# A decoder layer on one core: slot info by one three-column product per token block, variance and mean squares by column groups and transposes

### What is the reference?

```python
# convolution branch: LayerNorm over 512 channels, then silu and a projection
u = jax.nn.silu(layer_norm(u, ln_g, ln_b))
return u @ w_proj
# recurrence branch: RMS norm over the 128 features of each of 4 heads
o = rms_norm(o, norm_g.reshape(H, Dh)) * jax.nn.sigmoid(g)
# experts: each token's gate for its four experts scales that expert's hidden activations
h = jax.nn.silu(a) * u * gates[..., None]
routed = jnp.einsum('tef,efd->td', h, w_dn)
```

### Which lines change?

`gate_tok` holds per block and pair three columns: the two experts' gates and the token number. Slot info is one product per block, with all 128 slots of a pair as weights and three columns as moving data; VectorE picks two of the three for each half. The variance and the mean squares are products with 32 equal columns of weights in four column groups, a copy out of PSUM and two transposes; the four groups of the variance are summed by a reduction. The later steps of both normalisations come a turn later, the Silus among them.

```diff
-        gate_tok = area(at + 384, TB, NE, 2)
+        gate_tok = area(at + 384, TB * NPAIR, 3).rearrange("p (b n) v -> p b n v", b=TB)
...
-                pool_e.iota(gate_tok[:, b, :, 1], [[0, NE]], base=b * P + 1, channel_multiplier=1,
+                pool_e.iota(gate_tok[:, b, :, 2], [[0, NPAIR]], base=b * P + 1, channel_multiplier=1,
...
                 branch_gate(0, m)
-                if m == 6:
+                if m == 7:
                     act.wait_ge(s_cn, 1)
                     for c in range(4):
                         ins = nc.scalar.activation(conv[:, c, :], conv[:, c, :], ACT.Silu, ...)
...
-                if m == 3:
+                if m == 2:
+                    dve.wait_ge(s_vp, 1)
+                    V.tensor_copy(cvs[:, 2 * SEQ:3 * SEQ], banks(7)[:, SEQ:2 * SEQ]).then_inc(s_vs, 1)
+                if m == 4:
                     dve.wait_ge(s_var, 1)
-                    rsqrt(crs, banks(7)[:, SEQ:SEQ + TB])
+                    link(V.tensor_reduce(crs, banks(7)[:, SEQ:2 * SEQ].rearrange("p (b c r) -> p b c r", b=TB, c=4)[:, :, :, 0],
+                                         AX.X, ALU.add))
+                    rsqrt(crs, crs)
                     diagonals(cvs[:, 0:SEQ], crs, TB).then_inc(s_cdg, 1)
-                if m == 5:
+                if m == 6:
                     dve.wait_ge(s_csp, 1)
                     V.tensor_tensor(conv, conv, over_blocks(banks(7)[:, SEQ:2 * SEQ]), ALU.mult).then_inc(s_cn, 1)
...
                 merge(1, m)
-                if m == 2:
+                if m == 1:
+                    dve.wait_ge(s_mp, 1)
+                    V.tensor_copy(ls[:, 0:SEQ], banks(2)[:, 0:SEQ]).then_inc(s_msb, 1)
+                if m == 3:
                     dve.wait_ge(s_ms, 1)
-                    rsqrt(rrs, banks(2)[:, 0:8])
+                    rsqrt(rrs.rearrange("p (h b) -> p h b", h=NH_R),
+                          banks(2)[:, SEQ:2 * SEQ].rearrange("p (b h r) -> p h b r", b=TB, h=NH_R)[:, :, :, 0])
                     diagonals(ls, rrs, 8).then_inc(s_rdg, 1)
-                if m == 4:
+                if m == 5:
                     dve.wait_ge(s_rsp, 1)
...
-                V.tensor_copy(slot_info[:, p % 2, :], banks(2)[:, 0:2]).then_inc(s_si, 1)
+                V.tensor_copy(slot_info[0:CAP, p % 2, :], banks(2)[0:CAP, 0:3:2])
+                V.tensor_copy(slot_info[CAP:2 * CAP, p % 2, :], banks(2)[CAP:2 * CAP, 1:3]).then_inc(s_si, 1)
...
                 if m == 2:
                     pe.wait_ge(s_sqr, 1)
+                    for c in range(4):
+                        ins = T.matmul(banks(7)[NE * c:NE * (c + 1), SEQ:2 * SEQ], mean_w[:, 0:NE], conv_sq[:, c, :], start=True, stop=True)
+                    ins.then_inc(s_vp, 1)
+                if m == 3:
+                    pe.wait_ge(s_vs, 1)
                     for b in range(TB):
-                        for c in range(4):
-                            ins = T.matmul(banks(7)[:, SEQ + b:SEQ + b + 1], conv_sq[:, c, b * P:(b + 1) * P], mean_w[:, 0:1],
-                                           start=(c == 0), stop=(c == 3))
+                        ins = T.transpose(banks(7)[:, SEQ + b * P:SEQ + (b + 1) * P], cvs[:, 2 * SEQ + b * P:2 * SEQ + (b + 1) * P], ident)
                     ins.then_inc(s_var, 1)
-                if m == 4:
+                if m == 5:
                     pe.wait_ge(s_cdg, 1)
...
                     pe.wait_ge(s_osq, 1)
-                    for n in range(8):
-                        ins = T.matmul(banks(2)[:, n:n + 1], fz[:, n * P:(n + 1) * P], mean_o[:, 0:1], start=True, stop=True)
+                    for hh in range(NH_R):
+                        ins = T.matmul(banks(2)[NE * hh:NE * (hh + 1), 0:SEQ], mean_o[:, 0:NE], hd(fz, hh), start=True, stop=True)
+                    ins.then_inc(s_mp, 1)
+                if m == 2:
+                    pe.wait_ge(s_msb, 1)
+                    for b in range(TB):
+                        ins = T.transpose(banks(2)[:, SEQ + b * P:SEQ + (b + 1) * P], ls[:, b * P:(b + 1) * P], ident)
                     ins.then_inc(s_ms, 1)
-                if m == 3:
+                if m == 4:
                     pe.wait_ge(s_rdg, 1)
...
                 for b in range(TB):
-                    for e in range(2):
-                        ins = T.matmul(banks(2)[e * CAP:(e + 1) * CAP, 0:2], window[p % 2][:, b, e * CAP:(e + 1) * CAP],
-                                       gate_tok[:, b, 2 * p + e, :], start=(b == 0), stop=(b == 1))
+                    ins = T.matmul(banks(2)[:, 0:3], window[p % 2][:, b, :], gate_tok[:, b, p, :], start=(b == 0), stop=(b == 1))
                 ins.then_inc(s_gt, 1)
```

More of the change, by code:

```diff
@@ L273, in build @@
         s_pl = sem("level_products_ready"); s_pc = sem("level_products_taken")
-        s_on = sem("rnn_o_in_psum"); s_osq = sem("rnn_o_squares_ready"); s_ms = sem("rnn_ms_ready")
+        s_on = sem("rnn_o_in_psum"); s_osq = sem("rnn_o_squares_ready"); s_ms = sem("rnn_ms_ready"); s_mp = sem("rnn_ms_in_psum"); s_msb = sem("rnn_ms_copied"); s_vp = sem("conv_var_in_psum"); s_vs = sem("conv_var_copied")
         s_rdg = sem("rnn_rstd_diagonal"); s_rsp = sem("rnn_rstd_spread")
@@ L1147, in _ @@
                                         ALU.mult, ALU.mult))
-            step(V.tensor_copy(gate_tok[:, :, :, 0], gate))
+            step(V.tensor_copy(gate_tok[:, :, :, 0:2], gate.rearrange("p b (n e) -> p b n e", e=2)))
             link(V.tensor_scalar(rank_in, sel, -1000.0, 1000.0, ALU.mult, ALU.add))
```

### What did one profiled run look like?

How to read it: one execution, slowest core, us unless ns; L and a number is a source line. 1 busy time by engine, 2 the same in 40 slices (tenths; PEclk the granted TensorE clock), 3 DMA queues, 4 the chain that set the end, 5 groups by cost and what they waited for, 6 DMA issues and landing times.

```text
span 604.8 us, 7589 instructions
## 1 busy us (share of the span) xinstructions
PE 588.2 (97%) x3074; PEld 386.4 (64%) x3074; DVE 271.3 (45%) x589; ACT 118.3 (20%) x223; POOL 41.4 (7%) x70
## 2 busy tenths in 40 slices
PE   8999999998999999999999999999999999999993
PEld 6788888856788898888854874544443333333341
DVE  4227999869777831311123663342422222222216
ACT  4221111661411320000001310111111111111110
POOL 4110000000000001000001101000001000000000
PEclk9999999999999999999999999999999999999997
DMA  9996844133300049279065635999999999999921
GB/s 288 388 382 228 284 168 175 71 139 139 140 1 2 1 148 382 64 233 364 1 261 193 242 140 195 401 391 422 412 421 420 421 423 419 421 423 418 422 88 72
DMA packets 37383, 154.27 MB, mean 255 GB/s; under 512 B 2430, under 2 KB 3716, under 8 KB 25060
## 3 DMA queue, kind: packets, MB, share of 16 engines
q1 hardware_dynamic: 35284, 147.91, 62.6%
q0 software_dynamic: 1488, 4.62, 2.3%
q10 hardware_dynamic: 576, 1.25, 0.6%
HBM read 152.70 MB, written 1.06 MB: 254 GB/s over the span
## 4 chain that ended last, share of the span: by engine, by line
PE 89%; DVE 6%; ACT 3%; issue 1%; DVEq 0%; ACTq 0%
PE ps L1307 36%; PE ps L1630 18%; PE ps L1646 9%; PE ps L1315 5%; PE ps L1617 4%; PE ps L1598 3%; PE ps L1545 2%; PE ps L1320 1%; PE ps L1458 1%; DVE pool L1231 1%; PE ps L1653 1%; PE ps L1680 1%; PE ps L1429 1%; PE ps L1606 1%; PE ps L1564 1%
## 5 line engine op out<-in xcount | busy, mean ns | idle before, releaser
L1307 PE MATMUL ps<-hT,ring 128*128 128x256 f32 x864 | 192.6, 380 | 0.3 <-DVEq L989 0.3
L1307 PEld LDWEIGHTS ps<-hT,ring 128*128 128x128 f32 x864 | 163.0, 190 | 24.1 <-issue 2.2
L1630 PE MATMUL ps<-ring,hT 128*64 128x512 f32 x384 | 84.8, 592 | 0.0
L1630 PEld LDWEIGHTS ps<-ring,hT 128*64 128x64 f32 x384 | 28.0, 137 | 54.4 <-issue 54.4
L1231 DVE SCALAR_TENSOR_TENSOR pool<-pool,ps 128x256 f32<-128x256 f32 x16 | 10.9, 682 | 98.5 <-ACT pool L755 98.5
L1245 DVE TENSOR_TENSOR y_low<-ps,y_high 128x512 fp32r<-128x512 f32 x32 | 22.1, 691 | 60.7 <-ACT y_high L762 60.7
L936 DVE SCALAR_TENSOR_TENSOR pool<-pool 128x256 f32<-128x256 f32 x120 | 47.8, 478 | 0.3
L1307 PE MATMUL ps<-pool,ring 128*128 128x256 f32 x192 | 45.3, 379 | 0.0
L1646 PE MATMUL ps<-ring,consts 128*64 128x512 f32 x192 | 43.8, 598 | 0.4 <-ACT consts L759 0.4
L1307 PEld LDWEIGHTS ps<-pool,ring 128*128 128x128 f32 x192 | 36.5, 190 | 5.0
L1044 DVE SCALAR_TENSOR_TENSOR pool<-pool,ps 128x256 f32<-128x256 f32 x16 | 6.7, 421 | 67.9 <-ACT pool L707 67.9
(11 more groups left out here) (285 smaller groups left out, 611.1 us busy)
## 6 DMA issues: line engine op xcount, KB each, us to landing
ring<-in_w_expert_gu SPq DMA_DIRECT2D x48, 1024.0 KB, 11.3
ring<-in_w_in SPq DMA_DIRECT2D x14, 2048.0 KB, 15.3
ring<-in_w_expert_dn SPq DMA_DIRECT2D x24, 1024.0 KB, 10.6
pool<-in_w_expert_gu SPq DMA_DIRECT2D x16, 1024.0 KB, 9.0
pool<-in_w_expert_dn SPq DMA_DIRECT2D x8, 1024.0 KB, 10.8
ring<-in_w_out SPq DMA_DIRECT2D x2, 2048.0 KB, 14.6
ring<-in_w_att_proj SPq DMA_DIRECT2D x1, 2048.0 KB, 7.8
ring<-in_w_conv_proj SPq DMA_DIRECT2D x1, 2048.0 KB, 7.6
```

The source lines that it names most:

```text
L1307: ins = T.matmul(dst, w[:, k, c0:c0 + m], src[:, k, :], start=(k == 0), stop=(k == nk - 1))
L1630: ins = T.matmul(banks(2)[e * CAP:(e + 1) * CAP, :], xw[p % 2][:, k, e * CAP:(e + 1) * CAP], w[:, k % 4, :], start=(k == 0), stop=(k == KD ...
```

### How long did it take before?

| What | Before |
|---|---|
| Median of 3 runs | 606.38 us (605.95 to 606.56) |
| Profiled execution, its own time | 606.96 us |
| Span of its profile | 604.8 us |
| TensorE matmuls busy | 588.2 us, 97% |
| VectorE busy | 271.3 us, 45% |
| ScalarE busy | 118.3 us, 20% |
| TensorE's share of the chain that ended last | 89% |
| Variance products (L1497), busy | 1.9 us, 16 matmuls |
| Mean square products (L1519), busy | 1.8 us, 16 matmuls |
| Slot info products (L1606), all pairs | 128 matmuls of median 198 ns, 362 to 575 us |

### Faster or slower?

The kernel needs nearly the same time, 0.22% more.

| What | Before | After |
|---|---|---|
| Median | 606.62 us (605.76 to 607.21, 8 executions) | 608.21 us (607.09 to 608.41, 8 executions) |
| Ratio of after to before | | 1.0022, 95% interval 1.0013 to 1.0030 |
| Profiled execution, its own time | 606.96 us | 607.50 us |
| Span of its profile | 604.8 us | 605.4 us |
| Matmuls busy, number | 588.2 us, 3074 | 585.7 us, 2998 |

The kernel is slower by 1.6 us by the medians (the interval of the ratio gives 0.8 to 1.8 us). There is less matmul time and yet a later end, so a wait has come in. The groups by line of the page after show it; the last column is idle time before the group and who ended it.

What follows compares the result with a forecast made beforehand. The prediction took TensorE to bound the kernel, busy 588.2 of 604.8 us. Its terms, -1.0 (variance), -1.0 (mean squares), -0.3 (VectorE's product), +1.8 (slot info) and +3.3 (Silu wait), summed to +2.8 us: 609.1 us, range 607.3 to 610.4.

Steps and rivals of the forecast that it cites:

- a change within 0.2%: Whole kernel: the case that the time after stays within 0.2% of the time before; chance 0.10.
- The wait for the Silus: Before the next branch: TensorE stands still until turn 7's gate, a table load and the four Silus end; +3.3 us.
- The slot info: Sixteen pairs: four 128-column loads take 0.44 us where eight 64-column loads took 0.31 us per pair; about +1.8 us.
- Variance and mean squares: Both normalisations: products in column groups of 32 run side by side, plus two transposes, replacing sixteen instructions; -1.0 us each.
- The 0.3 us forecast back from VectorE's product moved out of turn 5: Turn 5: taking VectorE's product with the rstd out of it gives perhaps 0.3 us back.

Runs made afterwards that it cites:

- the second comparison: The changed kernel timed once more, unaltered, beside the kernel before, for a second profile: 608.10 us against 606.86 us, ratio 1.0026.

### Why was the prediction right in its outcome and wrong in parts of its sum?

**The outcome.** Forecast was a slower kernel, 609.1 us between 607.3 and 610.4; measured were 608.21 us, 1.6 us more than before (interval 0.8 to 1.8 us) where 2.8 us had been forecast. The interval of the ratio, 1.0013 to 1.0030, doesn't rule out a change within 0.2%, to which the forecast gave a chance of 0.10. The main cause is the forecast's largest term: the four Silus moved one turn later, and TensorE stood still for them. With that one line put back the changed kernel took 603.83 us, 2.8 us less than the kernel before, so the rest of the change is a gain and the Silus' new place turns it into a loss. They cost 4.4 us in it.

**The wait for the Silus, +3.3 us: right in mechanism and length.** The forecast was that the last gate of the branch, a table load and the Silus would follow each other while TensorE stands still. Gate (0.47 us), table load (1.28 us) and Silus (2.07 us) did follow the end of turn 7 without a gap; TensorE waited 3.06 us, and the next branch ran 3.3 us later relative to its other work. With the Silus alone moved and the wait filled with useless matmuls the kernel took 610.39 against 606.86 us, +3.5 us, which is about the wait's length by itself.

**The price of the wait beyond its length: missing in the prediction.** With the Silus alone moved, the kernel took 612.03 us against 606.61, 5.4 us more. Behind the wait its granted clock was 0.50 for about 3.4 us, and sixteen matmuls took 5.41 instead of 3.72 us. With six extra products in the wait the clock stayed at 1.00 and the time fell to 610.39 us. In the changed kernel the same price comes in a part of the executions: 11 of 16 had a mean clock of 0.991 or less and spans of 605.8 to 608.4 us, the others 604.8 to 605.4 us; with the wait filled none of ten was below 0.993, and the median fell from 608.10 to 607.10 us. That the wait costs this 1 us beyond its length is shown by the filling, and the mean clocks point to the clock's fall. Where the fall lay in those executions no profile shows, since both profiled ones had none; why it comes in some executions and not in others is open. The Trainium skill, "TensorE: Matmul & The Clock Gate", section "HAM oscillation — how this bites in real kernels", says that idle gaps bring the clock down and that the work behind them runs at half speed; the kernel with the Silus alone moved agrees, with 0.50 behind the gap, but for the first 0.7 us of the work, which still had the full clock. Both profiles of the changed kernel, with the same gap and 1.00 behind it, do not.

**The slot info, forecast as +1.8 us: the failed step, wrong in sign.** It gave -1.2 us (605.44 against 606.61 us with this part alone). The forecast had compared only how long the weight loads last, eight of 64 columns in 0.31 us with four of 128 columns in 0.44 us, and the 0.44 us were right. (Sixteen times this difference would be 2.1 us, further off still.) It passed over the idle time of 0.17 us that the profile before shows in front of the narrow loads, and that wide loads don't have behind wide transposes: the narrow ones began 0.37 us after the transposes, the wide ones after 0.17 us. Each pair won 0.08 to 0.09 us net. That the cost lies in going from 128-column to 64-column work and back was shown by moving the old, narrow products next to the down products, which are narrow too: with nothing removed the kernel took 602.57 instead of 606.61 us. The Trainium skill, "TensorEngine Tiling (Array Packing)", section "Key Properties", states "Mode switching requires drain"; by that rule the products at their old place pay for two switches, and the trace agrees, with 0.53 us there and 0.22 us at the new place.

**Variance and mean squares, forecast as -1.0 us each: right in mechanism, the second a little too large.** They gave -1.05 and -0.8 us. Four column groups of 32 ran side by side: eight matmuls of 256 columns held TensorE for 0.57 us, where eight of them with 128-column weights took 1.72 us. (The forecast had 0.45 us for them, though half of the 1.1 us that it read for sixteen is 0.55.) The mean squares won less: their old products took 1.7 us where the variance's took 1.8, their transposes 0.22 us instead of 0.17, and the matmuls in front of the new products held TensorE 0.1 us longer. VectorE had room for its extra copies, 277.4 instead of 271.3 us busy.

**The 0.3 us forecast back from VectorE's product moved out of turn 5: not there.** The only idle time of this length credited to VectorE stands before the 64-column products of turn 7, and it is 0.33 us before and after the change; the same 0.33 us, put down to "issue", stand before the 64-column products of the levels. It was the same change of width, put down to VectorE because its semaphore came last.

**The cancellation.** Schedule alone gives -1.05 - 0.8 - 1.2 + 3.3 = +0.25 us; the changed kernel with its wait filled measured +0.24 us (607.10 against 606.86). What the wait costs beyond its length adds 1.0 us in the median, together +1.2 us, which is what the second comparison measured (608.10 against 606.86 us); the first had +1.6 us. Single executions were up to 3 us longer. The forecast's slot term was 3.0 us too high (+1.8 instead of -1.2), and against that 1.0 us behind the wait was missing, 0.3 us were taken off that weren't there, and the mean squares were taken 0.2 us too well; that the measured 608.21 us lay in its range is partly luck.

### What carries over to other kernels?

When a step is moved a turn later, follow it to its reader: here the latest place that hid the table load and the Silus was one turn earlier, and one line turned -2.8 us into +1.6 us. An idle gap of TensorE is to be priced with what the clock may do behind it; if the gap can't be removed, useless matmuls in it can pay (1.0 us in the changed kernel, 1.6 us in the one with the Silus alone moved).

What these short products cost was not how long they last but the distance between the groups around them. Read the distance from the group before to the group after, and put products beside others of the same width: 4.0 us here, more than the 2.8 us that the whole change gives without the Silus' new place.

### What did the runs show of the hardware that was not expected?

- Behind an idle time of 3.06 us the granted clock fell to 0.50 only after work had begun again: from about 221.2 to 224.6 us (worked out from the mean clocks 0.61 and 0.68 of the two windows at its ends), where TensorE restarted at 220.48 us. The kernel with the Silus alone moved had the same mean clock, 0.992, in all four executions; in the changed kernel, with the same wait about 0.7 us earlier in its profile, 5 of 16 executions show no sign of it in clock or span.
- A change from 128-column to 64-column weights shows as an idle time of the weight loads of 0.17 us behind short transposes and 0.33 to 0.37 us behind long matmuls, and is credited to "issue" or to whichever semaphore came last. The matmuls lose less by it, about 0.1 us behind matmuls of 256 columns.
- Eight weight loads of 32 columns last 0.16 us, and 0.41 us of "issue" follow before the next wide load. How much of that is a change of width and how much the matmuls still running isn't shown.
